# The early merge gate's product ahead of the mLSTM gates' product, the two in each other's bank

### Which function is being tuned?

```python
def block(x, conv_r, h_r, conv_m, C, n, m, ...):
    u = rmsnorm(x, norm_mix)
    xr, gr, xm, zm, pi, pf, ga, gb = split(u @ w_in)   # pi, pf: 8 columns each; ga, gb: 1024 each
    xr_c, conv_r_new = causal_conv(xr, conv_r, cw_r, cb_r)
    h_seq, h_last = rglru(xr_c, h_r, wa, ba, wx, bx, lam)
    y_a = h_seq * jax.nn.gelu(gr)
    ...                                                # xm -> q, k, v
    ig = pi + b_if[:H_ML]
    lf = jax.nn.log_sigmoid(pf + b_if[H_ML:])
    h_m, C_new, n_new, m_new = mlstm_chunkwise(q, k, v, ig, lf, C, n, m)
    y_b = jax.nn.sigmoid(zm) * h_m
    mix = jax.nn.sigmoid(ga) * (y_a @ wpa) + jax.nn.sigmoid(gb) * (y_b @ wpb)
    x = x + mix @ w_out
    ...                                                # channel mixer
```

### Which lines change?

The two products trade order and slot: the early block of gb is multiplied first, into slot A, and the mLSTM gates second, into slot B. ScalarE copies slot A out right behind the square root of the last RG-LRU block, and stores the copy from there. VectorE reads the gates from slot B, and ScalarE's wait for that goes to slot B's semaphore.

```diff
--- before.py
+++ after.py
@@ -65,9 +65,9 @@
 
 CHUNK = 512
 W_RG = 0
-W_GATES = W_RG + 7 * KB
-W_EARLY = W_GATES + 2
-W_WPA = W_EARLY + 2
+W_EARLY = W_RG + 7 * KB
+W_GATES = W_EARLY + 2
+W_WPA = W_GATES + 2
 W_X0 = W_WPA + 2 * KB
 
 
@@ -577,9 +577,9 @@
         with sp.Fori(1, KB // 2) as i:
             rg_pair(i)
         for q in range(2):
+            fetch(W_EARLY + q, q, D_GB + 4 + q)
+        for q in range(2):
             fetch(W_GATES + q, q, D_GATES + q)
-        for q in range(2):
-            fetch(W_EARLY + q, q, D_GB + 4 + q)
 
         def wpa(n):
             for q in range(2):
@@ -947,9 +947,9 @@
 
 
         pe.wait_ge(s_drA, A_G)
-        product(0, full(W_GATES), *U)
+        product(0, full(W_EARLY), *U)
         pe.wait_ge(s_drB, B_G)
-        product(1, full(W_EARLY), *U)
+        product(1, full(W_GATES), *U)
 
 
         def ao(i):
@@ -1321,6 +1321,11 @@
                 convolve(n + 1)
             act.wait_ge(r_p, n + 1)
             a(acc[:, TH, :], acc[:, TH, :], ACT.Sqrt, r_gain, scale=-1.0)
+            if last:
+                act.wait_ge(s_chunk, W_EARLY + 2)
+                nc.scalar.activation(as3(rpre[:, 0:COLS]), slot_a, ACT.Copy).then_inc(s_drA, 1)
+                act.wait_ge(s_drA, A_AO)
+                act.dma_start(gb_d[0], rpre[:, 0:COLS]).then_inc(s_fill[0], 16)
             if not last:
                 x_hi(n + 1)
 
@@ -1351,7 +1356,7 @@
 
         act.wait_ge(w_pre, 1)
         a(row(IG), row(IG), ACT.Identity, w_act, bias=small[0:HEADS, S_BIF:S_BIF + 1])
-        act.wait_ge(s_drA, A_AO)
+        act.wait_ge(s_drB, B_AO)
         a(row(LF), acc[32:32 + HEADS, LF, :], ACT.Identity, w_act, bias=small[32:32 + HEADS, S_BIF:S_BIF + 1])
 
 
@@ -1361,15 +1366,9 @@
             act.dma_start(ga[:, half, :], src.rearrange("a p c -> p (a c)")).then_inc(ga_in[half], 16)
 
         act.wait_ge(ga_st, 16 * KB)
-        act.wait_ge(s_chunk, W_GATES)
+        act.wait_ge(s_chunk, W_EARLY)
         for half in range(2):
             ga_load(half, half)
-
-
-        act.wait_ge(s_chunk, W_EARLY + 2)
-        nc.scalar.activation(as3(rpre[:, 0:COLS]), slot_b, ACT.Copy).then_inc(s_drB, 1)
-        act.wait_ge(s_drB, B_G + 1)
-        act.dma_start(gb_d[0], rpre[:, 0:COLS]).then_inc(s_fill[0], 16)
 
         def ao(i, half, last=False):
             n = 2 * i + half
@@ -2158,8 +2157,8 @@
 
         dve.wait_ge(s_chunk, W_GATES + 2)
         dve.wait_ge(r_yhi, KB)
-        tt(as3(row(IG)), slot_a[0:HEADS], as3(rstd[0:HEADS]), ALU.mult, w_pre)
-        tt(as3(acc[32:32 + HEADS, LF, :]), slot_a[32:32 + HEADS], as3(rstd[32:32 + HEADS]), ALU.mult, s_drA)
+        tt(as3(row(IG)), slot_b[0:HEADS], as3(rstd[0:HEADS]), ALU.mult, w_pre)
+        tt(as3(acc[32:32 + HEADS, LF, :]), slot_b[32:32 + HEADS], as3(rstd[32:32 + HEADS]), ALU.mult, s_drB)
 
         dve.wait_ge(w_act, 2)
         def some_rows(first, end):
```

### Where does the old version spend its time?

The page is one execution under the profiler, slowest core; times in us unless marked ns, Lnnn a source line. Parts: engine busy times, 40 slices in busy tenths (PEclk is TensorE's granted clock), DMA queues, the critical chain, the costliest instruction groups (busy, mean ns, idle before and its releaser), DMA issues.

```text
span 2175.6 us, 37452 instructions
## 1 busy us (share of the span) xinstructions
PE 2141.6 (98%) x14230; PEld 2118.0 (97%) x14230; DVE 1445.2 (66%) x1509; ACT 715.4 (33%) x944; POOL 1099.7 (51%) x767
## 2 busy tenths in 40 slices
PE   7999999999999999999999999999999999999998
PEld 7999999999999999999999999999999999999988
DVE  6676776156767676867676755676978744456876
ACT  4433434213232332323232311234344433323332
POOL 3556565342434342333334244457777767688630
PEclk9999999999999999999999999999999999999999
DMA  3212213431212121111212132573545556627522
GB/s 132 67 57 59 67 55 93 151 98 55 67 44 66 46 74 57 54 57 49 66 44 66 44 105 85 177 243 134 198 164 199 171 195 225 233 93 260 178 60 83
DMA packets 96866, 237.83 MB, mean 109 GB/s; under 512 B 9457, under 2 KB 14705, under 8 KB 91921
## 3 DMA queue, kind: packets, MB, share of 16 engines
q1 hardware_dynamic: 58256, 109.58, 16.7%
q10 hardware_dynamic: 38528, 127.12, 16.2%
HBM read 172.18 MB, written 64.49 MB: 109 GB/s over the span
## 4 chain that ended last, share of the span: by engine, by line
PE 92%; DMA 3%; DVE 1%; ACT 1%; POOL 1%; issue 1%; ACTq 0%; SPq 0%; POOLq 0%; DVEq 0%
PE ps L849 55%; PE ps L1107 25%; PE ps L1204 5%; PE ps L1017 2%; PE ps L1050 2%; PE ps L1053 1%; PE ps L1032 1%; DMA form_lo<-hid_forms 1%; PE ps L1058 1%; PE ps L1004 1%; DMA rstd<-in_w 1%; DVE acc L1940 1%; DMA last_x<-hid 0%; DMA late_forms<-rstd 0%; PE ps L1005 0%
## 5 line engine op out<-in xcount | busy, mean ns | idle before, releaser
L739 POOL TENSOR_TENSOR w_hi<-w_raw,ones 128x512 fp32r<-128x512 f32 x218 | 263.0, 1206 | 815.4 <-PE ps L849 781.8
L849 PE MATMUL ps<-u_hi,w_hi 128*128 128x364 f32 x1560 | 347.8, 331 | 12.6 <-DVE u_lo L1937 9.8
L742 POOL TENSOR_TENSOR w_lo<-w_raw,w_hi 128x512 fp32r<-128x512 f32 x218 | 347.0, 1592 | 17.1
L849 PE MATMUL ps<-u_hi,w_lo 128*128 128x364 f32 x1560 | 345.2, 329 | 0.0
L849 PE MATMUL ps<-u_lo,w_hi 128*128 128x364 f32 x1560 | 344.7, 329 | 0.0
L849 PEld LDWEIGHTS ps<-u_hi,w_hi 128*128 128x128 f32 x1560 | 271.5, 189 | 13.6 <-issue 11.6
L849 PEld LDWEIGHTS ps<-u_lo,w_hi 128*128 128x128 f32 x1560 | 272.1, 189 | 0.0
L849 PEld LDWEIGHTS ps<-u_hi,w_lo 128*128 128x128 f32 x1560 | 272.0, 189 | 0.0
L1107 PE MATMUL ps<-form_hi,hi 128*128 128x274 f32 x784 | 164.0, 291 | 2.5 <-DMA form_lo<-hid_forms 1.0
L1107 PE MATMUL ps<-form_hi,w_hi 128*128 128x274 f32 x776 | 162.9, 291 | 1.4 <-POOL w_lo L759 0.9
L1107 PE MATMUL ps<-form_hi,lo 128*128 128x274 f32 x784 | 163.8, 290 | 0.0
(11 more groups left out here) (308 smaller groups left out, 4438.6 us busy)
## 6 DMA issues: line engine op xcount, KB each, us to landing
w_raw<-in_w SPq DMA_DIRECT2D x282, 256.0 KB, 2.6
form_lo<-hid_forms ACTq DMA_DIRECT2D x21, 1096.0 KB, 10.1
rstd<-in_w SPq DMA_DIRECT2D x50, 256.0 KB, 2.7
hid_forms<-acc ACTq DMA_DIRECT2D x12, 822.0 KB, 6.3
form_hi<-hid_forms ACTq DMA_DIRECT2D x9, 1096.0 KB, 7.7
bc<-out_rows ACTq DMA_DIRECT2D x8, 1092.0 KB, 6.1
hid_forms<-stage ACTq DMA_DIRECT2D x6, 1096.0 KB, 4.5
hid_forms<-acc ACTq DMA_DIRECT2D x12, 548.0 KB, 7.3
```

The costliest lines, as they stand in the source:

```text
L739: nc.gpsimd.tensor_tensor(w_hi[:, c, :], w_raw[:, c, :], one, ALU.mult).then_inc(s_whi, 1)
L742: nc.gpsimd.tensor_tensor(w_lo[:, c, :], w_raw[:, c, :], w_hi[:, c, :].bitcast(F32), ALU.subtract).then_inc(s_wlo, 1)
L849: mm = nc.tensor.matmul(slots[slot][:, t, :], w, r(k)[:, t * TW:(t + 1) * TW], start=(k == 0 and n == 0), stop=(k == last_k and n == 2))
```

### How long did it take before?

| | before |
|---|---|
| time, median of 3 | 2178.89 us |
| the profiled execution: time | 2177.44 us |
| its span in the trace | 2175.6 us |
| TensorE busy | 2141.6 us (98%) |
| VectorE busy | 1445.2 us (66%) |
| ScalarE busy | 715.4 us (33%) |
| GpSimd busy | 1099.7 us (51%) |
| TensorE's share of the chain that ended last | 92% |
| mean granted TensorE clock | 0.997 |

### Faster or slower?

Change in run time: -0.14%.

The changed kernel takes 2176.57 us, the median of 22 runs (2173.89 to 2180.94), beside 2179.44 us for 22 runs of the kernel before (2175.52 to 2184.59). The ratio is 0.9986, with a 95% interval of 0.9980 to 0.9993: 3.1 us less, between 1.5 and 4.4 us.

What follows compares the result with a forecast made beforehand. The prediction took TensorE as the bound where the change acts; 1.75 us of wait removed less 0.7 us returned gave 1.05 us, so 2177.8 us, 0.05% faster, with a range of 2175.4 to 2180.4 us.

Steps and rivals of the forecast that it cites:

- TensorE is the bound, with one wait of 1.75 us: Branch A's first product: TensorE streams matmuls without a gap except 1.75 us idle, until VectorE has read slot A out.
- ScalarE has room for the merge gate's copy in 6.95 us of idle time behind the last square root: ScalarE before ya_hi: the copy takes 1.05 us inside 6.95 us idle, freeing slot A near 348.2 us.
- The gates' read-out comes 1.1 us later and moves the whole row chain: VectorE's gate read: starts 1.1 us later as the gates' product ends at 357.56 us, moving the row chain behind it.
- Slot B is therefore read out too late, and 0.7 us come back as a wait: Slot B's first branch A result: read out at 394.3 us, TensorE asks at 393.6, so it waits about 0.7 us.
- All later waits follow TensorE's own progress, so the gain is kept: Behind slot B's wait: every reuse has room and later waits count from TensorE's progress, so the remaining gain should stay.

### Why was the prediction right in its time and wrong in one term?

The main cause of the measured gain is that branch A's first product no longer waits for slot A (branch A is the eight products behind the two swapped ones; they take accumulator slots A and B in turn). TensorE stood idle for 1.75 us there, until VectorE had read the mLSTM gates out; after the change branch A starts 1.90 us earlier, in traces that start alike. Three runs bear it out. With the products swapped but ScalarE's copy back in its old place, the wait was 5.08 us and the kernel slower than before (2184.94 beside 2179.17 us, ratio 1.0013, 1.0003 to 1.0022). With the order left alone and only the wait removed, by another copy, it took 2176.75 us (ratio 0.9989, 0.9978 to 1.0000), against 2176.57 for the full change. With the wait filled by useless matmuls it took 2180.84 us, no gain (ratio 1.0006, 0.9997 to 1.0015).

Step by step:

- *TensorE is the bound, with one wait of 1.75 us.* Right. The wait was worth 1.90 us.
- *ScalarE has room for the merge gate's copy in 6.95 us of idle time behind the last square root.* Right: it ran from 347.81 to 348.88, and ScalarE's next step, ya_hi, did not move (354.86 beside 354.85 in the second profile of the kernel before).
- *The gates' read-out comes 1.1 us later and moves the whole row chain, the small operations of VectorE and ScalarE on the gates' rows.* The first half is right (358.42 beside 357.29), the second wrong. The copy that left ScalarE's queue had held back the table load for the exponential. Now the load runs under VectorE's step, and the exponential starts 0.15 us earlier than before (363.62 beside 363.77). One useless copy put back there moved the exponential by 1.1 us.
- *Slot B is therefore read out too late, and 0.7 us come back as a wait.* This is the failed step, and the mis-sized term: 0.7 us forecast, 0 measured. Slot B's first result of branch A was read out by 390.75 us, and TensorE needed the slot at 394.22. Two things made that room: the table load, and the store of slot A's first result, which took 3.3 us from its issue to that of the load behind it, against 6.3 and 5.8 in the two profiles of the kernel before. In profiles that start alike, the read-out of slot A's first result came 0.2 us earlier than before (376.55 beside 376.78) and that of slot B's 2.8 us (389.45 beside 392.21), so most of the room is the store's. It was not needed, by an estimate from these rows: 2.5 us more for the store would have ended the read-out at about 393.3, still ahead of 394.22. Even 1.1 us more on the row chain, by one useless copy, left no wait; about 4.5 us more, by four, left waits of 1.28 us for slot A and 0.34 for slot B.
- *All later waits follow TensorE's own progress, so the gain is kept.* The medians fit that. In single executions it is covered by others: of the profiled ones, that of the changed kernel had a wait of 2.6 us near 1812 us that neither the kernel before nor the changed kernel with one copy added had, and that of the kernel before a half-clock stretch near 497 us.

The sum should have been 1.9 us, 2177.0 us. The measured 3.1 us has an interval of 1.5 to 4.4 us, which holds 1.9 but not the 1.05 us that were forecast. That the time came out within the forecast range owes something to luck: the range is 5 us wide, wider than the whole effect. Whether the other 1.2 us are more than scatter stays open. One candidate was the granted clock: its mean was 0.9968 over 67 executions of the unchanged kernel, and 0.9974, 0.9971 and 0.9973 in the changed kernel, the one with the wait removed in the other way and the one with a copy added; at 2.3 us for each 0.001, the slope over 33 executions of the unchanged kernel, 0.0005 would be 1.2 us. But filling the wait left it at 0.9968 and gained nothing, and one series of 11 executions of the unchanged kernel had 0.9974 as well. How the store's landing time comes about stays open too. With nothing changed ahead of it but useless matmuls it took 4.2 us. The earlier store of the merge gate is not needed for a short one: with that store in its old place it took 3.1 us (products swapped) and 3.0 us (products in the old order, the wait removed).

The Trainium skill, "TensorE: Matmul & The Clock Gate", Part 1, says that the monitor behind TensorE's clock gate runs freely and does not restart with the kernel. The traces are in line with it, though they do not prove it: the same 2.56 us wait near 495 us was followed by a half-clock stretch in the two profiles of the kernel before (granted clock 0.61 from 496 to 500 us) and by none in the changed kernel's (1.00). It is no property of the change: the profile of the changed kernel with one copy added has the stretch again (0.57).

### What carries over to other kernels?

When two results wait in two accumulators, put the one that a free engine can read out at once into the accumulator that is needed next, and look for the read-out's place in idle time ahead of the busy engine's next step. Moving an operation also frees the queue it leaves: follow what now starts earlier there, a table load for instance, before charging the delay of the chain behind it. A swap of order alone is not the gain: without the early read-out it cost 5.08 us of wait.

### What did the runs show of the hardware?

- A half-clock stretch follows some waits and not others. Behind the 5.08 us wait TensorE ran at half clock from 364.3 to 368 us, for 1.7 us of lost time on top of the wait; behind the 1.75 us wait the clock stayed at 1.00 in both profiles of the kernel before.
- A straight line through 33 executions of the unchanged kernel gives 2.3 us of time for each 0.001 of mean clock (0.995: 2185.58 us on average, 0.996: 2181.75, 0.997: 2178.20, 0.998: 2178.57), so the clock goes with a good part (about 40% of the variance) of the scatter that a 2 us gain has to be seen against. Only two of the 33 had 0.995, and the clock is on record to 0.001.
- The table load took 1.28 us, and where ScalarE had nothing queued it ran while the instruction behind it was still waiting for its operand: load at 362.29, operand ready at 363.58, exponential at 363.62. The Trainium skill, "ScalarE: Activation LUTs", What ACT_TABLE_LOAD costs, has the load at about 1283 ns, which the trace matches, and a switch of sets at about 2.66 us in total with the drain; here the exponential followed 0.05 us behind the load, so the measured cost is 1.3 us.
- The same 546 KB store took 3.0 to 6.3 us from its issue to the issue of the load that waits for it, at the same place of the program, over eight profiles.
